# Norm statistics moved away from their tile's work, and the final scaling moved from GpSimd to VectorE, in a two-layer decoder trunk

### What is the reference?

```python
h = concatenate([meta, x], axis=1)                 # [B, 16 + 2048, D]
for l in range(2):
    hn = rmsnorm(h, norm_mix_w[l])
    q, k, v, og, ig, fg, u, gb, gc = split(hn @ w_in[l])
    hm = sigmoid(og) * rmsnorm(mlstm_group(q, k, v, ig, fg), mlstm_norm_w[l])
    hc = short_conv_group(u, gb, gc, conv_w[l])
    h = h + concatenate([hm, hc]) @ w_out[l]
    hf = rmsnorm(h, norm_ffn_w[l])
    h = h + (silu(hf @ w_gate[l]) * (hf @ w_up[l])) @ w_down[l]
out = rmsnorm(h, norm_final_w)[:, 16:]
# rmsnorm(x, w) = x * rsqrt(mean(x * x) + eps) * w
```

### What was edited?

In the first half's `WAVE`, squares and sums become an item of their own (`S`), placed after the next load, and the norm matmuls of a chunk are held until two `v` units have been issued behind it. The sum over feature blocks becomes four halving adds in place of one reduce over a strided view. `meta` lands as whole rows in a scratch tile, and ScalarE copies it to `hT`. For the second half, x is fetched twice: a first pass squares and sums it during the third gate/up block of the first half's layer 1, a second pass only makes `hb` during the `down` units. Its statistics are finished by two row matmuls and two column groups at the start of those units, in place of eight pairs. All final scaling is done by VectorE.

```diff
+WAVE = [("L", 0), ("L", 1), ("S", 0), ("N", 0), ("V0", 0), ("L", 2), ("S", 1), ("N", 1), ("V0", 1), ("L", 3), ("S", 2), ("N", 2),
...
                     if kind == "L":
                         add("load", c=i)
-                        add("sum", c=i)
...
+                    elif kind == "S":
+                        add("square", c=i)
+                        add("sum", c=i)
...
+                    if (hf, l, bi) == (0, 1, 2) and 1 <= j <= 9:
+                        if j <= 8:
+                            work.append(Work("square", 1, 0, c=j - 1))
+                        if j >= 2:
+                            work.append(Work("sum", 1, 0, c=j - 2))
+                            work.append(Work("fetch_x", 1, 0, c=j, s=0) if j < 8 else Work("fetch_x", 1, 0, c=j - 8, s=1))
...
-                                c, part = divmod(count - 2, 3)
-                                if 0 <= c < 8:
-                                    if part == 0:
-                                        work.append(Work("load", 1, 0, c=c))
-                                    elif part == 1:
-                                        work.append(Work("sum", 1, 0, c=c))
-                                        if c < 6:
-                                            work.append(Work("fetch_x", 1, 0, c=c + 2))
-                                    else:
-                                        work.append(Work("norm", 1, 0, c=c, u=(take(),)))
+                                if count in (1, 2):
+                                    work.append(Work("nrow", 1, 0, g=count - 1, groups=tuple(GROUPS[1]), u=(take(),), s=1))
+                                    work.append(Work("ncol", 1, 0, g=count - 1, groups=tuple(GROUPS[1]), u=(take(),), s=1))
+                                c, part = divmod(count - 1, 3)
+                                if part == 0 and 0 <= c < 8:
+                                    work.append(Work("load", 1, 0, c=c))
+                                    if c < 6:
+                                        work.append(Work("fetch_x", 1, 0, c=c + 2, s=1))
...
+            if hf == 0 and c == 0:
+                return scr[:, 0, 0:KC * NM].rearrange("p (k t) -> p k t", k=KC)
...
-                    if held is not None:
-                        norm_of(held)
-                        held = None
+                    for x in held:
+                        x[1] += 1
+                    while held and held[0][1] >= 2:
+                        norm_of(held.pop(0)[0])
...
-                    e.tensor_reduce(rrow[:, t0:t0 + n], x_square(it.hf, it.c).rearrange("p k t -> p t k"), mybir.AxisListType.X,
-                                    ALU.add).then_inc(*x_summed.mark((it.hf, it.c)))
+                    for half in (8, 4, 2):
+                        e.tensor_tensor(sq[:, 0:half, :], sq[:, 0:half, :], sq[:, half:2 * half, :], ALU.add).then_inc(*x_added.mark((it.hf, it.c, half)))
+                        e.wait_ge(*x_added.at((it.hf, it.c, half)))
+                    e.tensor_tensor(o, sq[:, 0, :], sq[:, 1, :], ALU.add).then_inc(*x_summed.mark((it.hf, it.c)))
...
-                elif it.kind == "scale" and it.s == 1:
+                elif it.kind == "scale":
...
-                    e.tensor_tensor(h, h, acc[:, t0:t0 + tn].unsqueeze(1).broadcast_to([128, 4, tn]), ALU.mult).then_inc(*scaled_dve.mark((it.hf, t0, it.j)))
+                    e.tensor_tensor(h, h, acc[:, t0:t0 + tn].unsqueeze(1).broadcast_to([128, 4, tn]), ALU.mult).then_inc(*scaled.mark((it.hf, t0, it.j)))
...
+                if it.kind == "load" and (it.hf, it.c) == (0, 0):
+                    e.wait_ge(*x_in[0].at(0))
+                    e.activation(hT[:, :, 0:NM], x_tile(0, 0), AF.Copy).then_inc(*x_used.mark("meta"))
+                elif it.kind == "square":
+                    e.wait_ge(*x_in[it.c].at((it.hf, 0) if it.hf else 0))
...
-                if it.kind == "scale" and it.s == 0:
-                    t0, tn = it.groups[it.g]
-                    h = hT[:, 4 * it.j:4 * it.j + 4, t0:t0 + tn]
-                    e.wait_ge(*row_ready.at((it.hf, 1, "down", t0)))
-                    e.wait_ge(*hb_ready.at((it.hf, "final", KC - 1, t0)))
-                    e.tensor_tensor(h, h, acc[:, t0:t0 + tn].unsqueeze(1).broadcast_to([128, 4, tn]), ALU.mult).then_inc(*scaled_pool.mark((it.hf, t0, it.j)))
```

More of the change, by code:

```diff
@@ L30 @@
 FINAL_GROUPS = ((0, 512), (512, 256), (768, 256))
-WAVE = [("L", 0), ("L", 1), ("N", 0), ("V0", 0), ("N", 1), ("V0", 1), ("L", 2), ("N", 2), ("V0", 2), ("L", 3), ("N", 3), ("V0", 3),
[3 rows of a table removed]
-SCALE_DVE = [(), (2, 3), (0, 1, 2)]
+WAVE = [("L", 0), ("L", 1), ("S", 0), ("N", 0), ("V0", 0), ("L", 2), ("S", 1), ("N", 1), ("V0", 1), ("L", 3), ("S", 2), ("N", 2),
[4 rows of a table added]
 NSLOT = 4
@@ L160, in __init__ @@
                     self.ending[it.hf, it.l, it.kind, it.groups[it.g]] = order[-1]
-            if it.kind in ("nrow", "ncol"):
+            if it.kind in ("nrow", "ncol") and not it.s:
                 self.sum_of[id(it)] = self.ending[it.hf, it.l, phase, it.groups[it.g]]
@@ L411, in finish @@
                                     later.append([(1 + kq if (hf, g) != (1, 2) else 0) + 1, lambda kq=kq: work.append(
-                                        Work("scale", hf, l, g=g, j=kq, groups=parts, s=int(hf == 1 and kq in SCALE_DVE[g])))])
+                                        Work("scale", hf, l, g=g, j=kq, groups=parts))])
                         later.append([2, finish])
@@ L539, in build_nc @@
         banks = [es.enter_context(nc.psum_tensor(f"bank{i}", [128, 512], F32)) for i in range(8)]
+        xsum = mx[:, 14:16, :].rearrange("p a b -> p (a b)").bitcast(F32)[:, 0:NX]
         ident_f = cst[:, 0:128]
@@ L570, in build_nc @@
         col_ready = signal("col_ready")
-        scaled_pool = signal("scaled_pool")
-        scaled_dve = signal("scaled_dve")
+        scaled = signal("scaled")
+        x_added = signal("x_added")
+        x_used = signal("x_used")
         squares = signal("squares_ready")
@@ L596, in build_nc @@
             x_again, stored, consts, consts_bf, state_in, state_out, prep, hb_loaded, x_squared, x_summed, x_ln, x_row, x_col,
-            row_ready, col_ready, scaled_pool, scaled_dve, squares,
+            row_ready, col_ready, scaled, x_added, x_used, squares,
             ones_set, act_gates, dve_gates, og_ready, conv_done, res_sq, res_sum, hb_ready, silu_done, ff_ready,
@@ L616, in weight, with keys_scaled @@
             return lambda k, off, n: wb[w % NSLOT][:, k * width + off:k * width + off + n]
-        def scaled(hf, l, s):
+        def keys_scaled(hf, l, s):
             return st_kt.at((hf, l, s)) if s >= 2 else taken[BANK_A].at(lay.step[hf, l, s][0][1])
@@ L653, in norm_of @@
                 e.matmul(banks[b][0:n, 256:257], lhsT=rrow[:, t0:t0 + n], rhs=ones_f[:, 0:1], start=True, stop=True).then_inc(*full[b].mark(m))
-            held = None
+            held = []
             e.wait_ge(*consts.at("cols"))
@@ L659, in tensor @@
                 if it.kind == "norm":
[L660 to L663, removed]
+                    held.append([it, 0])
                 elif it.kind == "v":
@@ L708, in tensor @@
                         e.wait_ge(*ones_set.at((it.hf, it.l)))
-                        e.wait_ge(*scaled(it.hf, it.l, s - 1))
+                        e.wait_ge(*keys_scaled(it.hf, it.l, s - 1))
                         bank_free(it.u[1])
@@ L757, in tensor @@
                     b, m = it.u[0]
+                    src = xsum if it.s else acc
                     bank_free(it.u[0])
-                    e.wait_ge(*res_sum.at(lay.last_sum(it)))
-                    e.matmul(banks[b][:, 0:tn], lhsT=ones_f, rhs=acc[:, t0:t0 + tn], start=True, stop=True).then_inc(*full[b].mark(m))
+                    e.wait_ge(*(x_summed.at((1, 7)) if it.s else res_sum.at(lay.last_sum(it))))
+                    e.matmul(banks[b][:, 0:tn], lhsT=ones_f, rhs=src[:, t0:t0 + tn], start=True, stop=True).then_inc(*full[b].mark(m))
                 elif it.kind == "ncol":
                     b, m = it.u[0]
+                    src = xsum if it.s else acc
                     bank_free(it.u[0])
-                    e.wait_ge(*res_sum.at(lay.last_sum(it)))
+                    e.wait_ge(*(x_summed.at((1, 7)) if it.s else res_sum.at(lay.last_sum(it))))
                     for c in lay.cols_of(it):
                         t0, n = chunks[c]
-                        mm = e.matmul(banks[b][0:n, c:c + 1], lhsT=acc[:, t0:t0 + n], rhs=ones_f[:, 0:1], start=True, stop=True)
+                        mm = e.matmul(banks[b][0:n, c:c + 1], lhsT=src[:, t0:t0 + n], rhs=ones_f[:, 0:1], start=True, stop=True)
                     mm.then_inc(*full[b].mark(m))
@@ L785, in vector @@
                     wv = cols[:, C_NMW:C_NMW + KC].unsqueeze(2).broadcast_to([128, KC, n])
-                    e.wait_ge(*x_in[it.c].at(it.hf))
+                    e.wait_ge(*x_in[it.c].at((it.hf, 1) if it.hf else 0))
```

(54 more changed lines are left out.)

### What did one profiled run look like?

One profiled execution on the slowest core, in us unless ns is written; L12 is line 12 of the kernel. 1 busy time (PEld: TensorE's weight loads), 2 busy tenths in 40 slices (PEclk: granted clock), 3 DMA queues, 4 the chain that ended last, 5 costly groups with the idle time before them and its releaser, 6 DMA issues.

```text
span 5842.9 us, 83980 instructions; the slowest of 8 cores (5801.4 to 5842.9 us)
## 1 busy us (share of the span) xinstructions
PE 5674.8 (97%) x31322; PEld 3063.9 (52%) x31322; DVE 2131.6 (36%) x4076; ACT 1163.3 (20%) x2655; POOL 274.9 (5%) x421
## 2 busy tenths in 40 slices
PE   5999999999999999999879999999999999999997
PEld 4666666666677444444335544444445544444444
DVE  3454322323346332222454532222233453223224
ACT  2343100001443310000234321000023412000003
POOL 0000000000000000000020000000000000000001
PEclk7899999999999999999989999999999999999999
DMA  4435444444444534444345434444433333444433
GB/s 105 66 59 84 73 72 77 75 75 75 71 66 70 94 73 76 80 76 76 83 129 129 77 73 79 76 75 75 79 73 73 73 73 74 76 78 78 77 71 96
DMA packets 75225, 461.11 MB, mean 79 GB/s; under 512 B 9552, under 2 KB 13904, under 8 KB 32848
## 3 DMA queue, kind: packets, MB, share of 16 engines
q0 software_dynamic: 57888, 411.26, 40.4%
q1 hardware_dynamic: 16944, 44.46, 2.3%
HBM read 849.10 MB, written 17.83 MB: 148 GB/s over the span
## 4 chain that ended last, share of the span: by engine, by line
PE 95%; DVE 2%; issue 1%; ACT 1%; DMA 1%; DVEq 0%; ACTq 0%; SPq 0%
PE bank L644 89%; PE bank L676 4%; DVE rrow L794 1%; DMA hT<-x 1%; DVE hb L790 1%; ACT scr L1123 0%; PE bank L728 0%; PE bank L717 0%; PE bank L716 0%; PE bank L715 0%; PE bank L760 0%; DVE hT L972 0%; PE bank L652 0%; PE bank L737 0%; PE bank L729 0%
## 5 line engine op out<-in xcount | busy, mean ns | idle before, releaser
L644 PE MATMUL bank<-hb,wb 128*128 128x512 bf16 (+2 forms) x19072 | 3614.7, 352 | 2.1 <-ACT rrow L1142 1.9
L644 PEld LDWEIGHTS bank<-hb,wb 128*128 128x128 bf16 x19072 | 1870.1, 98 | 1698.0 <-issue 8.7
L644 PE MATMUL bank<-mx,wb 128*128 128x512 bf16 (+3 forms) x8752 | 1687.8, 356 | 7.5 <-DVE mx L909 7.5
L644 PEld LDWEIGHTS bank<-mx,wb 128*128 128x128 bf16 x8752 | 860.9, 98 | 830.6 <-issue 30.5
L1136 ACT ACTIVATE scr<-scr 128x512 f32<-128x512 f32 (+2 forms) x396 | 231.3, 584 | 2994.9 <-DVE scr L992 2994.8
L972 DVE TENSOR_TENSOR hT<-bank,hT 128x512 f32<-128x512 f32 (+3 forms) x584 | 366.4, 627 | 908.8 <-PE bank L644 908.5
L996 DVE TENSOR_TENSOR scr<-bank,scr 128x512 f32<-128x512 f32 (+2 forms) x396 | 251.3, 634 | 1006.6 <-PE bank L644 1004.6
L992 DVE TENSOR_TENSOR scr<-bank,rrow 128x512 f32<-128x512 f32 (+2 forms) x396 | 251.2, 634 | 655.1 <-PE bank L644 655.1
L676 PE MATMUL bank<-wb,hb 128*128 128x256 bf16 (+3 forms) x2176 | 272.6, 287 | 58.6 <-DVE hb L790 55.9
L979 DVE TENSOR_TENSOR acc<-acc,scr 128x512 f32<-128x512 f32 (+3 forms) x278 | 188.0, 676 | 259.5 <-ACT scr L1123 259.5
L676 PEld LDWEIGHTS bank<-wb,hb 128*128 128x128 bf16 (+1 forms) x2176 | 218.3, 102 | 103.7 <-issue 63.4
(11 more groups left out here) (114 smaller groups left out, 1932.2 us busy)
## 6 DMA issues: line engine op xcount, KB each, us to landing
wb<-w_gu POOLq DMA_DIRECT2D x176, 1024.0 KB, 8.8
wb<-w_in POOLq DMA_DIRECT2D x92, 1024.0 KB, 9.5
wb<-w_dn POOLq DMA_DIRECT2D x64, 960.0 KB, 8.5
wb<-w_out POOLq DMA_DIRECT2D x32, 1024.0 KB, 9.1
wb<-w_dn POOLq DMA_DIRECT2D x32, 896.0 KB, 8.4
hT<-x SPq DMA_DIRECT2D x16, 1024.0 KB, 11.4
out<-hT SPq DMA_DIRECT2D x12, 1024.0 KB, 4.3
qv<-x SPq DMA_DIRECT2D x8, 1024.0 KB, 6.0
```

The source lines that it names most:

```text
L644: mm = e.matmul(banks[b][:, 0:tn], lhsT=wap(k, off, 128), rhs=src[:, k, t0:t0 + tn], start=i == 0, stop=i == len(order) - 1)
```

### What were the times without the change?

| | |
|---|---|
| time, median of 3 runs | 5807.54 us (lowest 5807.15) |
| time of the profiled execution | 5844.44 us |
| its span, slowest core | 5842.9 us (cores 5801.4 to 5842.9) |
| TensorE matmul busy | 5674.8 us (97%) |
| VectorE busy | 2131.6 us (36%) |
| ScalarE busy | 1163.3 us (20%) |
| GpSimd busy | 274.9 us (5%) |
| GpSimd scaling, one 128x2048 f32 tile, from 3020 us on | 4508 ns |
| VectorE, one 128x36 step of the gates' split, from 3020 us on | about 4.4 us |
| VectorE `acc` add, 128x256 f32, last 58 us | 1436 ns |
| VectorE scaling, 128x1024 f32, last 58 us | 1647 ns |
| `meta` load, 128 KB, from issue to landing | 32.9 us |

### What did the forecast say?

TensorE was taken to bound nearly the whole kernel, with the change acting in four short stretches where it does not. Sum: 5807 - 60 - 8 - 35 - 5 = 5699 us, range 5665 to 5745.

### What happened to the run time?

The kernel now needs 1.4% less time.

The kernel after takes 5723.48 us (median of 4 runs, 5722.30 to 5725.52), 84 us less than the 5807.72 us of before: ratio 0.9856, 95% interval 0.9836 to 0.9875. Numbers in this document leave out executions in which the cores of one die ran at a lower granted clock; the times of the experiments are medians of the one to three executions that remain, and rows and medians of an experiment whose profiled execution was disturbed on one die are of the other die (rows of core 0).

A forecast was written before the change was run, and what follows sets the result against it.

The forecast's parts named there:

- 60 us for those units: Last `down` units of the first half: moving squares and sums to gate/up takes off 60 us, new row and column matmuls included.
- No harm where they went: Slower case: moved sums and scalings on VectorE hold up gate/up and the second half's start, about 5830 us; chance 0.02.
- 8 us at the gates' split: Gates' split from 3040 us: steps shrink without GpSimd, VectorE takes eight scalings; net 8 us off.
- 5 us at the end: Kernel's end: faster `acc` adds and more scaling on VectorE nearly cancel, 5 us off.
- 35 us at the start: Kernel's start: holding the norms, shorter sums and whole rows bring 35 us, the least certain term (15 to 50).

### Why was the prediction right, and where it missed?

The forecast was 5699 us, a gain of 108 us just under 2%; the time is 5723.5 us, a gain of 84 us or 1.4%. The main cause of the gain is that the statistics of the second half's x no longer stand among the last down units of the first half: with that part of the change alone the kernel took 5746.3 us, 61 us less than before. Three of the four terms came out within 2 us; nearly the whole difference is the fourth, the start of the kernel, and the stated range was wide enough to hold it.

- **60 us for those units: right, 61.0 by the traces.** The step read a serial chain of residual sum, load, square and 3.60 us sum from 134 us in which 72 us of matmuls were done, and took all of it out of TensorE's way. The cause is double, which the forecast did not have to tell apart. With the norm matmuls alone moved three units later the kernel took 5778.7 us, 29 us less than before, and TensorE still waited 16.5 us of its 45.0 for the sums. Three units took 13.75 us for 9 us of matmuls, since VectorE and ScalarE, each in order, waited for one another's work for the next unit. The share of busy time did not show that: VectorE was at 18.65 us of 30.
- **No harm where they went: right.** In the third gate/up block TensorE stays busy 29.84 us of 30 in the stretches where the moved squares and sums run (2700 to 2760 us).
- **8 us at the gates' split and 5 us at the end: right.** With the scaling given back to GpSimd the kernel took 5741.7 us, 18 us more than after. The way to the gates' sum of the second half is then 10.0 us longer: steps of the split take 4.37 us beside GpSimd and 0.2 us without, and eight scalings of 2.28 us on VectorE delay the split less than that. The tail, from the last gates' sum to the end, was 1397.0 us before and is 1391.5 after; there an `acc` add fell from 1436 to 425 ns.
- **35 us at the start: the step that failed; it came out at 7 us, below its own bounds of 15 to 50.** By the gates' sum of the second layer the change is 7 us ahead (1535.0 to 1528.2). Two kernels that differ by the start alone (both with the statistics moved and the scaling on GpSimd) took 5746.3 and 5741.7 us, but on two chips on which the kernel before itself differed by more than these 4.6 us. The step took three things as gains that add: 20 us of waiting on `hb`, the low clock, and the earlier first chunk.
  - The low clock of 0.71 was that of one of two cores that ran late in the profiled execution. On core 4 the clock from 80 to 110 us was 0.89 before and is 0.89 after.
  - The earlier chunk is real: the first 128 tokens are multiplied into `hb` at 25.0 us instead of 37.8, and TensorE waits 15.9 us instead of 35.3 for its first matmuls. By 60 us it had issued 30 matmuls more (104 against 74, core 4).
  - After that the pace was no better, 236 matmuls in 40 us against 243 before. The wait on `hb` shrank only from 21.0 to 18.1 us, and the wait of the norm matmuls on their sums grew from 2.2 to 15.9 us, since a chunk's square stands in ScalarE's queue behind evictions of v units, and its sum waits for it. Putting loads, squares and sums ahead of those v units, with nothing else changed, brought 15 us more (5708.5 us, 328 matmuls in the same 40 us on core 7, where the kernel after has 240, and TensorE never idle).
  - Keeping 2 MB of weights out of the way of x brought nothing (5722.9 us), though x landed sooner. The trace of that run has VectorE load a chunk every 8.4 us right behind the gates' eviction of the chunk before, with no wait for x after the first chunk; so the order of the queues seems to bind before 60 us too. No run changed the order there, so that is read and not shown. Why about 3 us of the earlier start are lost again between the first two gates' sums stays open.

### What carries over to other kernels?

On engines that work in order, an item costs not its duration but the waits of everything queued behind it, on every engine in its chain: moving only the matmul that waits brought half here, 29 of 61 us, and the vector and scalar work that feeds it had to move as well. Before summing idle times as gains, ask for each what the engine would wait for next: at the start of this kernel two waits shrank by 22 us together (on core 4), and a third grew by 14. Look at more than one core before a low clock is counted as a gain: here it was that of two cores of eight. Elementwise work on GpSimd should be counted with what it does to small VectorE operations beside it: it cost 18 us here.

### What did the runs show of the hardware?

Four halving adds over 128x2048 f32 take 1.22 + 0.69 + 0.43 + 0.29 = 2.63 us (2.9 us from the start of the first to the end of the last), the single reduce over the strided view 3.6 us. A `meta` load of 128 KB whose rows were scattered on arrival took 32.9 us beside the other loads, as whole rows 13.3 us; yet on core 4 the DMA engines stayed busy with the first loads until about 60 us in both kernels. Granted clock and idle time go together in the down units: with TensorE busy 18.74 us of 30 the clock was 0.79 of full speed, a mix of its two levels 1.2 and 2.4 GHz, and 1.00 once it was busy throughout.
